# Loading the five pieces of x through GpSimd's DMA queue instead of SyncE's

## What was changed

The five `dma_start` of x leave SyncE's program and stand at the head of GpSimd's program, before its memsets. Sizes, order, destinations and semaphores are as before.

```diff
@@ block.sync
             for i, (k, end) in enumerate(PIECES):
                 sp.dma_start(raw[:, 0, CW * k:CW * end], stream[0, :, CW * k:CW * end]).then_inc(first_loaded[i], 16)
-                sp.dma_start(xraw[:, k:end, :], xT[:, k:end, :]).then_inc(x_loaded[i], 16)
             sp.dma_start(raw[:, 1, :], stream[1]).then_inc(raw_loaded[1], 16)
@@ block.gpsimd
         def _(pool):
+            for i, (k, end) in enumerate(PIECES):
+                pool.dma_start(xraw[:, k:end, :], xT[:, k:end, :]).then_inc(x_loaded[i], 16)
             steps = [0]
```

## The computation

```python
proj = x @ w_in[l]                       # 1024 -> 7236 columns, split among four mixers and four gates
o_a, o_b, o_c, o_d = four attention variants of the split columns
gates = sigmoid(gate_logits)
y = sum(gates[:, :, i] * (branches[i] @ w_branch[l, i]) for i in range(4))
x = layer_norm(ALPHA * x + y @ w_out[l], ln_mix_g[l], ln_mix_b[l])
hg, hu = split(x @ w_ffn_in[l], 2)
x = layer_norm(ALPHA * x + (silu(hg) * hu) @ w_ffn_out[l], ln_ffn_g[l], ln_ffn_b[l])
```

## Where the time went without the edit

| | us |
|---|---|
| median of 3 runs | 887.14 (887.03 to 889.59) |
| the profiled execution | 887.8, its span 886.1 |
| TensorE matmuls busy | 862.6 (97% of the span) |
| VectorE / ScalarE / GpSimd busy | 477.0 / 340.0 / 30.0 |
| SyncE's queue (q1), data moved | 77.34 MB, 24.2% of 16 engines' span |
| GpSimd's queue (q0), data moved | 6.86 MB, 2.3% |

### One profiled run, no edit

How to read it: one execution, slowest core, us unless ns; L and a number is a source line. 1 busy time by engine, 2 the same in 40 slices (tenths; PEclk the granted TensorE clock), 3 DMA queues, 4 the chain that set the end, 5 groups by cost and what they waited for, 6 DMA issues and landing times.

```text
span 886.1 us, 10410 instructions
## 1 busy us (share of the span) xinstructions
PE 862.6 (97%) x4079; PEld 706.4 (80%) x4079; DVE 477.0 (54%) x770; ACT 340.0 (38%) x503; POOL 30.0 (3%) x84
## 2 busy tenths in 40 slices
PE   7999999999999999999999989999999999999995
PEld 4989887887778877777888768888888888888884
DVE  4254699895758649736273486644433443222227
ACT  4354357765535535542242452222222222211112
POOL 2500000000000000000000100000000000000001
PEclk8999999999999999999999999999999999999998
DMA  6541221211212112212226123322222232222202
GB/s 237 179 179 55 90 95 48 77 67 48 93 50 96 48 48 95 95 47 96 96 95 237 47 72 119 143 95 95 95 95 95 95 101 93 108 103 103 102 9 95
DMA packets 14152, 85.02 MB, mean 96 GB/s; under 512 B 1680, under 2 KB 1940, under 8 KB 5280
## 3 DMA queue, kind: packets, MB, share of 16 engines
q1 hardware_dynamic: 11952, 77.34, 24.2%
q0 software_dynamic: 2016, 6.86, 2.3%
q10 hardware_dynamic: 144, 0.26, 0.1%
HBM read 82.33 MB, written 2.13 MB: 95 GB/s over the span
## 4 chain that ended last, share of the span: by engine, by line
PE 88%; DVE 8%; ACT 2%; issue 1%; DMA 1%; POOL 0%; SPq 0%; DVEq 0%; POOLq 0%; ACTq 0%
PE bank L1041 59%; PE bank L1195 17%; PE bank L1166 4%; DVE w_lo L704 1%; PE bank L1140 1%; PE bank L1153 1%; PE bank L1065 1%; DVE sel L776 1%; PE bank L1123 1%; PE bank L1124 1%; DVE top L774 1%; PE bank L1253 1%; DMA xraw<-in_xT 1%; DVE resid L922 1%; DVE result L1008 1%
## 5 line engine op out<-in xcount | busy, mean ns | idle before, releaser
L704 DVE TENSOR_TENSOR w_lo<-raw,w_hi 128x2048 fp32r<-128x2048 f32 x69 | 158.2, 2292 | 210.8 <-ACT w_hi L470 188.2
L1041 PE MATMUL bank<-x_hi,w_hi 128*128 128x512 f32 x720 | 184.0, 394 | 2.4 <-DVE y L709 1.2
L1041 PE MATMUL bank<-x_lo,w_hi 128*128 128x512 f32 x720 | 178.2, 390 | 0.0
L1041 PE MATMUL bank<-x_hi,w_lo 128*128 128x512 f32 x720 | 177.9, 389 | 0.0
L1041 PEld LDWEIGHTS bank<-x_lo,w_hi 128*128 128x128 f32 x720 | 135.2, 188 | 28.6
L1041 PEld LDWEIGHTS bank<-x_hi,w_lo 128*128 128x128 f32 x720 | 135.1, 188 | 28.1
L1041 PEld LDWEIGHTS bank<-x_hi,w_hi 128*128 128x128 f32 x720 | 132.5, 188 | 31.1 <-issue 5.2
L470 ACT ACTIVATE w_hi<-raw 128x2048 fp32r<-128x2048 f32 x48 | 92.1, 1918 | 122.3 <-PE bank L1195 94.9
L1195 PE MATMUL bank<-w_hi,h_hi 128*128 128x512 f32 x176 | 56.8, 389 | 0.0
L1195 PE MATMUL bank<-w_hi,h_lo 128*128 128x512 f32 x176 | 56.8, 389 | 0.0
L1195 PE MATMUL bank<-w_lo,h_hi 128*128 128x512 f32 x176 | 56.7, 389 | 0.0
(11 more groups left out here) (218 smaller groups left out, 1044.4 us busy)
## 6 DMA issues: line engine op xcount, KB each, us to landing
raw<-in_stream SPq DMA_DIRECT2D x69, 1024.0 KB, 4.8
resid<-in_x POOLq DMA_DIRECT2D x1, 2048.0 KB, 8.2
xraw<-in_xT SPq DMA_DIRECT2D x3, 512.0 KB, 8.5
out<-result SPq DMA_DIRECT2D x3, 512.0 KB, 2.6
bias_b<-bias_vectors POOLq DMA_DIRECT2D x1, 1024.0 KB, 6.4
bias_a<-bias_vectors POOLq DMA_DIRECT2D x1, 1024.0 KB, 12.5
ln_g<-in_g POOLq DMA_DIRECT2D x2, 512.0 KB, 7.6
ln_b<-in_b POOLq DMA_DIRECT2D x2, 512.0 KB, 8.7
```

The costliest lines, as they stand in the source:

```text
L704: dve.tensor_tensor(w_lo[:, s, :], raw[:, s, :], w_hi[:, s, :].bitcast(f32), ALU.subtract).then_inc(lo_ready, 1)
L1041: ins = pe.matmul(dst, lhs[a](k), rhs[b](k), start=n == 0, stop=n == n_all - 1)
```

## Forecast, written ahead of the run

TensorE was taken to bound the kernel, so only its standing still or running slowly at the start could be won: 887.1 - 2.4 (earlier third piece) - 1.2 (clock) = 883.5 us, range 881.2 to 887.2.

## Timing with the edit

Change in run time: +0.25%.

The changed kernel takes 889.5 us (median of 20 runs, 886.83 to 893.98), the kernel before 887.35 us (20 runs, 885.53 to 889.59). The ratio is 1.0025, 95% interval 1.0013 to 1.0037: the change costs about 2.2 us.

A forecast was written before the change was run, and what follows sets the result against it.

The forecast's parts named there:

- the load of the third piece bounds the start: Start of the kernel: TensorE waits 4.25 us for the third piece of x, which lands near 10.4 us.
- SyncE's issues would no longer be held up: SyncE's queue at the start: five issues leave it, where one issue at 4.57 us held it for 1.69 us.
- the landing of the third piece in GpSimd's queue: Load of x at the start: the third piece lands near 8 instead of 10.4 us, 2.4 us earlier.
- the forecast 2.4 us: Gain claimed at the start from the third piece of x landing near 8 instead of 10.4 us.
- Half of the 2.5 us of clock: Twelve matmuls after the pause, at clock 0.51: a shorter pause may keep the clock; 1.2 us counted as gain.
- the second chunk would be ready in time: Second weight chunk: issued earlier, so ready sooner; its rounding had ended at 21.53 us, 2 us before its use.
- what follows only shifts: Rest of the kernel after the start: everything follows TensorE, so the gains at the start carry to the total.
- The strongest way to the other side: Second chunk shares engines with last x pieces, landing 3 us later; TensorE stalls, 890 us; chance of slower 0.10.

## Afterwards

### Why the prediction was wrong

The forecast was 883.5 us, faster by 3.6; measured were 889.5 against 887.35 us. The kernel loads x in five pieces, each with its piece of the first weight chunk, and TensorE's longest wait in the first chunk is for the third piece. The main cause of the loss is that x reaches the core later through GpSimd's queue than it did through SyncE's, and TensorE waits for it. In three traces with x in GpSimd's queue and the second weight chunk loaded whole and not held back, ScalarE could round the third piece of x at 11.6, 12.4 and 13.0 us; before it was 10.5. With the same five loads in ScalarE's hardware queue, and the second chunk still free to overtake them, that step ran at 9.9 us in the trace, and the kernel took 885.6 us, 0.9984 of the time before (0.9971 to 0.9997). So the loss is not in splitting the loads over two queues but in which queue x went to.

Two things make GpSimd's queue late. It starts slowly: the first piece of x is rounded at 5.34 us instead of 4.11, and by 8 us the queue had moved 0.71 MB of x where ScalarE's had moved 1.05. The second weight chunk is not to blame for this part, for with SyncE made to wait for the last piece of x before it loads the chunk, it was 0.69 MB. Then x meets the second weight chunk, which no longer stands behind x in one queue. Between 8 and 12 us the two queues moved about as many packets (190 and 183), but those of the chunk are of 8 KB and those of x of 4 KB, so 1.03 MB went to SyncE's queue (the last of the first weights among it) and 0.68 MB to x. With the chunk held back, x got 1.36 MB in that time and the kernel took 887.9 us; with the chunk in packets of 2 KB, x got 1.07 MB and it took 888.3 us.

At the third piece the two parts can be told apart. With the chunk held back it was rounded at 10.9 us with GpSimd's queue, 0.4 later than before, and at 9.7 with ScalarE's, where ScalarE waited for weights and not for x; so the queue itself costs at least 1.2 us between these two. The chunk adds 0.7 to 2.1 us with GpSimd's queue (11.6 and 13.0 in two traces of the changed kernel), and 0.2 with ScalarE's (9.9). So the chunk is the greater part of the delay against the kernel before, but it does this harm only behind the slow start: between 8 and 10 us SyncE's queue moved 0.48 MB in 123 packets in the changed kernel, the chunk already among them, and 0.25 MB in 137 small packets with x in ScalarE's queue. In the time of the kernel the two parts were not told apart, because holding the chunk back also makes the chunk late: TensorE then waited 0.8 us for it, and 1.5 us with x in ScalarE's queue. Why GpSimd's queue starts slowly was not tested.

The Trainium skill, page DMA: Bandwidth & Descriptors, section Queues, rings and completion order, says that each DMA engine takes turns between the queues that have work, a packet at a time. The traces agree for the stretches in which the second chunk ran beside x: 67 packets against 74 between 10 and 12 us, and 312 against 290 between 8 and 12 us with the smaller packets. Between 6 and 8 us it was 164 against 69; whether GpSimd's queue had too little work there or missed its turns, no run shows. The page puts 9 to 17 descriptors into a typical packet; the profile's packets here hold one row of one partition (8 KB of the chunk), and it is by these that the turns come out even. The same page gives about 1 us to the first byte for GpSimd's path and 0.6 us for the hardware one, in its section Latency and other measured facts. The traces agree in the order but show more between them: the first 256 KB of x landed 4.0 us after the start of their issue in GpSimd's queue, and 2.8 in SyncE's, with the transfer itself and the weights beside it in both figures.

Point by point:

- That the load of the third piece bounds the start was right. TensorE's longest wait in the first chunk was for it before (4.25 us) and after (3.08 and 3.90 us in two traces).
- That SyncE's issues would no longer be held up was right: five took 2.31 us in a row. But the gain went to the second chunk, which is issued at 3.16 instead of 7.27 us.
- The step that failed is the landing of the third piece in GpSimd's queue. It was put near 8 us: some 3 us of issue and latency, 4 us for 1 MB at 0.25 MB per us, a pace read from the load of the residual, which had the engines nearly to itself, and 1 us for sharing. It came at 11.6 to 13.0 us. The 3 us stood on no row; with 1 us for the first 0.25 MB they put the first piece at 4 us, and it was rounded at 5.3 in the fast trace. From there to the third piece 4 us were allowed, and it took 6.3 (7.5 in the slower trace): the queue moved 0.11 MB per us between 6 and 8 us (0.22 MB) and 0.17 between 8 and 12 us (0.68 MB).
- The sum also put the weights of the third piece at nothing. Before, ScalarE waited for them until 9.19 us, and only then 0.64 us for x. In the two traces with x in ScalarE's queue, ScalarE waited for these weights, until 9.39 and 9.14 us, and not for x. So the forecast 2.4 us asked for earlier weights too, not for x alone.
- Half of the 2.5 us of clock was credited to a shorter pause. The credit was earned in one traced execution and not in the other: one kept the clock at 1.00 and took 886.9 us, the other fell to 0.58 and took 892.6 (2.2 us of that at a later stage). The mean clock over all runs did not rise; its median is 0.993 for both kernels. With the pauses filled by matmuls on zeros the kernel still took 889.5 us, 1.0024 of the time before. At equal mean clock (0.993), the changed kernel took 888.2 to 890.7 us, the kernel before 886.7 to 887.7. The clock adds scatter; it is not the main cause of the loss.
- That the second chunk would be ready in time was right: its rounding ended at 21.0 us instead of 21.5, before its use at 22.4.
- That what follows only shifts was right in the fast trace: from the start of the next slot to the end there were 862.6 us before and 862.7 after.
- The strongest way to the other side, the second chunk sharing the engines with x, is a part of what happened, but at the third piece already and not only at the last ones. Its 890 us came close to the 889.5; the slow start of GpSimd's queue was not in it.

### What to carry to other kernels

A single queue is also an order: here it kept the second chunk behind all of x. Whoever splits loads over two queues should ask what moves up in the queue that was relieved, and compare its packet size with that of the urgent loads, because here, where the chunk ran beside x, the two queues moved nearly equal numbers of packets (67 and 74), whichever load was needed first. It also matters which queue the urgent loads go to: the same five loads made the kernel slower in GpSimd's queue (1.0025 of the time before) and faster in ScalarE's (0.9984). And the pace of a queue is to be read from a stretch in which the other queue is as full as it will be, not from a load that ran alone.

### What the runs showed that was not expected

- Of two traces with nearly equal pauses before the third piece, one kept the full clock (3.08 us of waiting, then 1.00, the 2.4 GHz level) and one lost it (3.05 us in the kernel with ScalarE's queue, then 0.50, the 1.2 GHz level). The length of the pause alone did not tell which.
- The same happens at the first layer norm, some 500 us later: one trace had half clock from 520 to 525 us (12 matmuls), that of before had full clock (24). The times of the kernel before go with the mean clock: 886.4 to 886.9 us at 0.995, 890.3 at 0.989.
- Holding the second chunk back until all of x had landed helped with GpSimd's queue and not with ScalarE's: 1.0025 of the time before became 1.001, and 0.9984 became 1.0003. The intervals of each pair overlap, so the size of either step is uncertain.
